# Dilated attention at the end of a two-block transformer kernel: three banks to a class, one bank for the transposes

### What does this kernel compute?

```
idx = q_pos - offsets * dil[head]              # 129 offsets; dil = 1, 1, 4, 4, 16, 16
z   = einsum(q, k[idx]) * HEAD_DIM ** -0.5     # HEAD_DIM = 64
z   = where(idx >= 0, z, -inf)
p   = exp(z - max(z)); denom = sum(p)
o   = einsum(p, v[idx]) / denom
lse = max(z) + log(denom)
y_c = o * softmax(lse over the three groups)
y   = concat(y_a, y_b, y_c) @ w_out
```

### What does the change do?

The logits of a class lie in three neighbouring banks, 3 to 5 for even classes and 0 to 2 for odd ones; the second unit begins at column 768, and the middle bank holds the near keys of both. The transposes of a class go through bank 6 alone in three phases: four far blocks of the first unit, four of the second, and the four near blocks of both, each with a copy behind it. All results of a class go to bank 7. The logits of the next class come behind the first phase of a class. Both maxima of a class are awaited before the first exponential. Class 0's logits, maxima and first exponential are placed ahead of the last steps of stick-breaking attention, and the high and low part of its last pair (pair_hi, pair_lo) ahead of the second exponential and the sums. The order of the products in a class, and the mask of the near keys (twice as wide), are changed too.

```diff
-        BANKS_Z, BANKS_T, BANK_C = (0, 3), 5, (7, 2)
+        BANKS_Z, BANK_T, BANK_C = (3, 0), 6, 7
+        def unit(u):
+            first = BANKS_Z[u // 2 % 2] * S + u % 2 * (S + 2 * P)
+            return PS[:, first:first + S + 2 * P]
...
 ScalarE
             def class_hi(r):
-                act.wait_ge(s_co, 2 * r + 2)
+                act.wait_ge(s_co, r + 1)
...
             def window_exp(u):
+                act.wait_ge(s_cm, u // 2 * 2 + 2)
                 if u >= 4:
-                    act.wait_ge(s_ct, u - 3)
-                act.wait_ge(s_cm, u + 1)
+                    act.wait_ge(s_ct, 3 * (u // 2) - 3)
...
             for b in range(len(BESIDE), BLOCKS_B + 3):
+                if b == BLOCKS_B + 2:
+                    window_exp(0)
                 stick(b)
...
-            window_exp(0)
+            pair_hi(B_HEADS // 2 - 1)
             window_exp(1)
             window_norm(0)
             window_norm(1)
-            pair_hi(B_HEADS // 2 - 1)
             for r in range(1, 4):
                 for u in (2 * r, 2 * r + 1):
                     window_exp(u)
                 for u in (2 * r, 2 * r + 1):
                     window_norm(u)
-                if r >= 2:
-                    class_hi(r - 2)
-            class_hi(2)
+                class_hi(r - 1)
             class_hi(3)
...
 VectorE
+                if b == BLOCKS_B + 1:
+                    window_max(0)
+                    window_max(1)
+            pair_lo(B_HEADS // 2 - 1)
             window_sum(0)
             window_sum(1)
-            pair_lo(B_HEADS // 2 - 1)
             for r in range(4):
+                window_copy(r, 0)
                 if r < 3:
                     window_max(2 * r + 2)
                     window_max(2 * r + 3)
-                window_copy(2 * r)
+                window_copy(r, 1)
                 if r < 3:
                     window_sum(2 * r + 2)
-                window_copy(2 * r + 1)
+                window_copy(r, 2)
                 if r < 3:
                     window_sum(2 * r + 3)
-                if r >= 2:
-                    class_lo(r - 2)
-            class_lo(2)
+                if r > 0:
+                    class_lo(r - 1)
             class_lo(3)
...
 TensorE
+                near_keys(0, 1)
+                far_keys(1)
+                near_keys(0, 2).then_inc(s_near, 1)
+                far_keys(0).then_inc(s_cz, 1)
+                pe.wait_ge(s_near, r + 1)
+                near_keys(1, 1)
+                near_keys(1, 2).then_inc(s_cz, 1)
...
-                if b == BLOCKS_B + 2:
+                if b == BLOCKS_B + 1:
+                    suffix_sums(b - 3)
                     pe.wait_ge(s_qk, 1 + HEADS // 2 + 2 * (C_W // P))
                     pe.wait_ge(s_in["mask"], 16)
                     pe.wait_ge(s_zb, BLOCKS_B)
-                    pe.wait_ge(s_y2l, 4)
+                    window_logits(0)
+                    values(b - 4)
+                    continue
                 stick(b)
-                if b == BLOCKS_B + 2:
-                    window_logits(0)
...
+            def window_turn(r, part):
+                if part < 2:
+                    pe.wait_ge(s_cn, 2 * r + part + 1)
+                if r + part > 0:
+                    pe.wait_ge(s_cc, 3 * r + part)
+                for n in range(4):
...
             def window_values(r):
-                pe.wait_ge(s_cc, 2 * r + 2)
-                pe.wait_ge(s_y2l, 4 + r)
+                pe.wait_ge(s_cc, 3 * r + 3)
+                pe.wait_ge(s_y2l, 5 + r)
...
             for r in range(4):
+                window_turn(r, 0)
                 if r < 3:
-                    pe.wait_ge(s_cp, 2 * r + 2)
+                    pe.wait_ge(s_y2l, 5)
+                    if r > 0:
+                        pe.wait_ge(s_cp, 2 * r)
                     window_logits(r + 1)
-                window_turn(2 * r)
+                window_turn(r, 1)
                 if r > 0:
                     window_values(r - 1)
-                window_turn(2 * r + 1)
+                window_turn(r, 2)
             window_values(3)
```

More of the change, by code:

```diff
@@ L204, in build @@
         WS = sb("WS", [P, GROUPS, P], F32, st)
-        MK = sb("MK", [P, 4 * S + 2 * P], BF16, st)
+        MK = sb("MK", [P, 5 * S], BF16, st)
         st2 = ExitStack()
@@ L224, in build @@
         PC += [sb(f"PC{i}", [P, S + 2 * P], F32, st2) for i in (2, 3)]
-        PCT = [sb(f"PCT{i}", [P, S + 2 * P], F32, st2) for i in range(4)]
+        PCT = sb("PCT", [P, 4, S + 2 * P], F32, st2)
         st2.close()
@@ L312, in build @@
         s_cz = sem("s_cz")
+        s_near = sem("s_near")
         s_cm = sem("s_cm")
@@ L384, in both @@
             return PS[:, banks[0] * S:(banks[1] + 1) * S].rearrange("p (c s) -> p c s", s=S)[:, :, a:b]
-        BANKS_Z, BANKS_T, BANK_C = (0, 3), 5, (7, 2)
-        def two_banks(first):
-            return PS[:, first * S:first * S + S + 2 * P]
+        BANKS_Z, BANK_T, BANK_C = (3, 0), 6, 7
+        def unit(u):
+            first = BANKS_Z[u // 2 % 2] * S + u % 2 * (S + 2 * P)
+            return PS[:, first:first + S + 2 * P]
         PAIR_END = [4 * c + 3 for c in range(B_HEADS // 2)]
@@ L818, in class_hi @@
             def class_hi(r):
-                act.wait_ge(s_co, 2 * r + 2)
+                act.wait_ge(s_co, r + 1)
                 nc.scalar.activation(XH[:, 5:8, r::4],
-                                     ps[BANK_C[r % 2]][:, 0:3 * P].rearrange("p (c q) -> p c q", c=3),
+                                     ps[BANK_C][:, 0:3 * P].rearrange("p (c q) -> p c q", c=3),
                                      ACT.Copy).then_inc(s_y2h, 1)
             def window_exp(u):
+                act.wait_ge(s_cm, u // 2 * 2 + 2)
                 if u >= 4:
-                    act.wait_ge(s_ct, u - 3)
-                act.wait_ge(s_cm, u + 1)
-                nc.scalar.activation(PC[u % 4][:, :], two_banks(BANKS_Z[u % 2]), ACT.Exp, bias=cstat[:, 1, u:u + 1],
+                    act.wait_ge(s_ct, 3 * (u // 2) - 3)
+                nc.scalar.activation(PC[u % 4][:, :], unit(u), ACT.Exp, bias=cstat[:, 1, u:u + 1],
                                      accum_out=cstat[:, 2, u:u + 1]).then_inc(s_cp, 1)
@@ L1386, in class_lo @@
                 dve.wait_ge(s_y2h, 5 + r + 1)
-                v.tensor_tensor(XL[:, 5:8, r::4], ps[BANK_C[r % 2]][:, 0:3 * P].rearrange("p (c q) -> p c q", c=3),
+                v.tensor_tensor(XL[:, 5:8, r::4], ps[BANK_C][:, 0:3 * P].rearrange("p (c q) -> p c q", c=3),
                                 f32(XH[:, 5:8, r::4]), ALU.subtract).then_inc(s_y2l, 1)
             def window_max(u):
-                dve.wait_ge(s_cz, u + 1)
-                ch.link(v.reduce_max(cstat[:, 0, u:u + 1], two_banks(BANKS_Z[u % 2]), AX_X))
+                dve.wait_ge(s_cz, u // 2 * 2 + 2)
+                ch.link(v.reduce_max(cstat[:, 0, u:u + 1], unit(u), AX_X))
                 v.tensor_scalar(cstat[:, 1, u:u + 1], cstat[:, 0, u:u + 1], -1.0, None, ALU.mult)\
@@ L1398, in window_sum, with window_copy @@
                 v.reciprocal(cstat[:, 3, u:u + 1], cstat[:, 2, u:u + 1]).then_inc(s_crs, 1)
[L1400 to L1404, removed]
+            def window_copy(r, part):
+                dve.wait_ge(s_ct, 3 * r + part + 1)
+                if part == 0 and r >= 2:
+                    dve.wait_ge(s_co, r - 1)
+                u = r % 2 * 2
+                if part < 2:
+                    dst, src = PCT[:, u + part, 0:S], ps[BANK_T]
+                else:
+                    dst, src = PCT[:, u:u + 2, S:S + 2 * P], ps[BANK_T].rearrange("p (h s) -> p h s", h=2)
+                v.tensor_copy(dst, src).then_inc(s_cc, 1)
             for b in range(len(BESIDE) + 1, BLOCKS_B + 3):
@@ L1413, in _ @@
                             .then_inc(s_y2l, 1)
-            window_max(0)
-            window_max(1)
+                if b == BLOCKS_B + 1:
+                    window_max(0)
+                    window_max(1)
+            pair_lo(B_HEADS // 2 - 1)
             window_sum(0)
             window_sum(1)
-            pair_lo(B_HEADS // 2 - 1)
             for r in range(4):
+                window_copy(r, 0)
                 if r < 3:
@@ L1793, in window_logits, with far_keys, near_keys @@
             def window_logits(r):
-                for first in BANKS_Z:
-                    mm(ps[first], mask16[:, 0, :], MK[:, r * S:(r + 1) * S], start=True, stop=False,
+                first = BANKS_Z[r % 2]
+                for bank, mask in ((first, r), (first + 1, 4), (first + 2, r)):
+                    mm(ps[bank], mask16[:, 0, :], MK[:, mask * S:(mask + 1) * S], start=True, stop=False,
                        skip_group_check=True)
[L1798 to L1810, removed]
+                def far_keys(h):
+                    return mm(ps[first + 2 * h], FT[h * HD:(h + 1) * HD, 0, r::4], FT[h * HD:(h + 1) * HD, 3, :],
+                              start=False, stop=True, skip_group_check=True)
+                def near_keys(h, g):
```

(47 more changed lines are left out.)

### What did one profiled run look like?

The page is one execution under the profiler, slowest core; times in us unless marked ns, Lnnn a source line. Parts: engine busy times, 40 slices in busy tenths (PEclk is TensorE's granted clock), DMA queues, the critical chain, the costliest instruction groups (busy, mean ns, idle before and its releaser), DMA issues.

```text
span 1787.6 us, 21953 instructions
## 1 busy us (share of the span) xinstructions
PE 1725.0 (96%) x7798; PEld 1394.4 (78%) x7798; DVE 1128.6 (63%) x1438; ACT 684.8 (38%) x919; POOL 395.9 (22%) x170
## 2 busy tenths in 40 slices
PE   7999999999999899999999999999888899999997
PEld 6888788888887766778888888788547788888886
DVE  5566777776666865577777766574755577777222
ACT  4123444444324335444444322431553444444221
POOL 3444100001444330210000144444202200000343
PEclk9999999999999999999999999999999899999999
DMA  4233222233653220132222366322101222222331
GB/s 183 94 110 103 94 94 94 97 101 121 245 206 123 84 71 1 49 108 102 94 94 94 129 234 211 122 95 83 59 1 36 71 100 100 94 94 94 106 107 71
DMA packets 52042, 186.25 MB, mean 104 GB/s; under 512 B 5776, under 2 KB 5904, under 8 KB 51984
## 3 DMA queue, kind: packets, MB, share of 16 engines
q1 hardware_dynamic: 50832, 182.47, 30.0%
q10 hardware_dynamic: 1152, 2.99, 0.5%
HBM read 183.35 MB, written 2.10 MB: 104 GB/s over the span
## 4 chain that ended last, share of the span: by engine, by line
PE 88%; DVE 8%; ACT 2%; issue 1%; DMA 0%; POOL 0%; DVEq 0%; ACTq 0%; SPq 0%
PE ps L1469 27%; PE ps L1471 27%; PE ps L1470 27%; DVE RAB L1068 1%; PE ps L1682 1%; PE ps L1776 1%; PE ps L1689 1%; DVE stat L1180 1%; DVE acc L880 1%; PE ps L1708 0%; PE ps L1774 0%; DVE QXL L891 0%; DVE cstat L1392 0%; PE ps L1757 0%; DVE rb L884 0%
## 5 line engine op out<-in xcount | busy, mean ns | idle before, releaser
L495 POOL TENSOR_TENSOR WL<-raw,WH 128x1024 fp32r<-128x1024 f32 x157 | 384.8, 2451 | 1343.9 <-ACT WH L544 1343.9
L1469 PE MATMUL ps<-XH,WH 128*128 128x512 f32 x1496 | 588.0, 393 | 16.5 <-DVE XL L891 9.7
L1470 PE MATMUL ps<-XL,WH 128*128 128x512 f32 x1496 | 584.3, 391 | 0.0
L1471 PE MATMUL ps<-XH,WL 128*128 128x512 f32 x1496 | 584.0, 390 | 0.0
L544 ACT ACTIVATE WH<-raw 128x1024 fp32r<-128x1024 f32 x291 | 308.4, 1060 | 590.9 <-PE ps L1471 554.6
L1469 PEld LDWEIGHTS ps<-XH,WH 128*128 128x128 f32 x1496 | 282.2, 189 | 79.8 <-POOL WL L495 9.7
L1470 PEld LDWEIGHTS ps<-XL,WH 128*128 128x128 f32 x1496 | 282.3, 189 | 59.1 <-issue 1.0
L1471 PEld LDWEIGHTS ps<-XH,WL 128*128 128x128 f32 x1496 | 282.2, 189 | 59.0
L1471 PE MATMUL ps<-HH,WL 128*128 128x512 f32 x528 | 205.4, 389 | 0.0
L1469 PE MATMUL ps<-HH,WH 128*128 128x512 f32 x528 | 205.4, 389 | 0.0
L1470 PE MATMUL ps<-HL,WH 128*128 128x512 f32 x528 | 205.4, 389 | 0.0
(11 more groups left out here) (262 smaller groups left out, 1904.5 us busy)
## 6 DMA issues: line engine op xcount, KB each, us to landing
raw<-w_tiles SPq DMA_DIRECT2D x291, 512.0 KB, 3.2
ada<-ada_tiles SPq DMA_DIRECT2D x32, 512.0 KB, 5.4
trig<-ada_tiles SPq DMA_DIRECT2D x16, 512.0 KB, 6.9
out_x<-X SPq DMA_DIRECT2D x8, 256.0 KB, 2.0
X<-x_in SPq DMA_DIRECT2D x2, 512.0 KB, 8.7
X<-x_in ACTq DMA_DIRECT2D x2, 512.0 KB, 8.3
RAB<-c_in SPq DMA_DIRECT2D x2, 512.0 KB, 4.4
MK<-mask_in ACTq DMA_DIRECT2D x1, 576.0 KB, 5.0
```

The lines of the kernel that those rows point to most:

```text
L495: nc.gpsimd.tensor_tensor(WL[k % SPL][:, :], raw[:, k, :], f32(WH[k % SPL][:, :]), ALU.subtract).then_inc(s_lo, 1)
L1469: mm(bank, h, xh, start=first, stop=False)
L1470: mm(bank, h, xl, start=False, stop=False)
L1471: return mm(bank, lo, xh, start=False, stop=last)
```

### How fast was the old version?

| | |
|---|---|
| time, median of 3 runs | 1791.67 us (1790.66 to 1792.41) |
| profiled execution, its own time | 1789.32 us |
| span of its profile | 1787.6 us |
| granted TensorE clock, mean | 0.987 |
| TensorE matmul, busy | 1725.0 us (96%) |
| VectorE, busy | 1128.6 us (63%) |
| ScalarE, busy | 684.8 us (38%) |
| chain that ended last | PE 88%, DVE 8%, ACT 2%, issue 1% |

### What happened to the run time?

The edit hardly moved the run time (+0.49%).

The changed kernel took 1797.25 us (median of 6 runs, 1795.78 to 1800.24), the kernel before 1789.55 us (median of 6, 1787.05 to 1792.41): a ratio of 1.0049, 95% interval 1.0037 to 1.0061, or 8.8 us more (the two medians lie 7.7 us apart). The forecast was 1797 us.

What follows compares the result with a forecast made beforehand. Nothing was taken as saturated: a loop of short TensorE, VectorE and ScalarE steps counts one to one. Rounds and tail +2.7 us and clock +2.5 us gave about +5 us: 1797 us, between 1792 and 1802 in 8 of 10 cases.

Steps and rivals of the forecast that it cites:

- the serial round: Classes 1 to 3: next logits wait for this class's scaling and transposes, so each class takes about 8.7 us.
- the split of a result: On ScalarE from class 2 on: comes due before the next exponential and delays it 0.84 us, making the round 9.5 us.
- a loss of 0.1 and 1.8 us: The two rounds between the masks of classes 1, 2 and 3: new 8.7 and 9.5 us against old 8.6 and 7.7.
- 1.9, nothing and 0.8 us, 2.7 in all: Stage's added time: 0.1 and 1.8 us in the rounds, nothing from class 0's early logits, 0.8 us before the tail.
- The clock, +2.5 us: TensorE idles more each round; lower clock costs logits and transposes up to 2 us a class, half taken over three classes.
- the sum of +5 us: Whole kernel: +2.7 us from rounds and tail plus +2.5 us from the clock, about +5 us, giving 1797 us.
- Class 0's early logits, counted as nothing: Start of the stage: no gain, as they delay the last stick-breaking block, whose values still hold up the second exponential.
- The logits at 2.96 us: Each class's round: time from first mask to first maximum, taken as 2.96 us from the old kernel's trace.
- The other side, 1789 us: Rival: class 1's 2.31 us wait goes, clock stays up, rounds shorten by a microsecond: 1789 us; no chance of its own given.

### Why was the prediction right in time and direction and wrong in several of its terms?

**The measured outcome and its main cause.** The changed kernel is 0.49% slower (interval 0.37 to 0.61%), 8.8 us by this ratio. In the profiled executions the loss lies in the dilated-attention stage, here from the split of the second stick-breaking pair to the first product of the output projection: it went from 46.57 to 54.72 us. The main cause is a longer path through each class of queries. The logits of a class stand behind the first transposes of the class before, so that logits, two maxima, two exponentials, a scaling and the transposes follow one another and the second set of logit banks is never used ahead of time. In the old layout this move alone, with nothing else of the change, made the kernel 0.43% slower (0.29 to 0.58%) and the stage 7.0 us longer. The rest of the change costs too: with the logits put back in front of the transposes in the changed kernel, it was still 0.25% slower than the old one (0.15 to 0.35%) and its stage 4.6 us longer. The two don't add up: 7.0 and 4.6 us alone, 8.2 us together.

**The direction and the serial round: right.** The prediction said that one class becomes one serial round (from the masks of a class to those of the next), and the chain of the changed kernel has just these links in the first of its rounds. In the next the split of a result stands in front of the exponentials, as the prediction had it; it waits for the value products, which stand on the chain there in place of the maxima. With the clock held at its upper level by products of no use in TensorE's waits the first round took 8.91 us, where the prediction's sum was 8.7; the next one took 9.35 us, where it had 9.5 with the split of a result in front of the exponential. The split cost 0.4 us there, not 0.84.

**What was subtracted from it: wrong.** The prediction took the old rounds as the trace showed them, 8.6 and 7.7 us, and found a loss of 0.1 and 1.8 us. Those rounds already held time at the clock's lower level (granted clock 0.72 and 0.86), the new ones were summed at the upper. With its waits filled in the same way the old kernel's round is 6.84 us. Like against like, the two rounds lose 4.6 us (18.26 against 13.68), the way to class 1's logits 1.3 us and the way from class 3's to the output projection 1.8 us: 7.7 us, where the prediction had 1.9, nothing and 0.8 us, 2.7 in all.

**The clock, +2.5 us: wrong.** It was counted as new. The changed kernel does lose 5.7 us of its stage to the lower level (54.72 against 49.00 us with filled waits), but the old kernel lost 5.3 us to it as well (46.57 against 41.30). The times of the whole kernels say the same: filling the waits takes 0.36% from the changed kernel and 0.35% from the old one. By the stages the change added 0.4 us. So one term was 5.0 us too small and the other 2.1 us too large, and the sum of +5 us stood closer to the 8.8 than its parts deserve. That the forecast of 1797 us met the measured 1797.25 us so closely is luck once more: it was counted from 1791.67 us, the median of the first three runs of the old kernel, and the median of all six is 1789.55 us. On the clock the Trainium skill ("TensorE: Matmul & The Clock Gate", section "HAM oscillation — how this bites in real kernels") says that an engine whose short bursts are parted by waits falls back to the lower rate again and again; the trace agrees, with 0.86 and 0.81 in the stages that wait and 1.00 in the same stages with the waits filled. The page's example waits for DMA; in these two stages TensorE waited for ScalarE and VectorE, 2.46 us at most.

**Class 0's early logits, counted as nothing: they gave nothing, but what follows them cost.** The early logits, maxima and exponential gave nothing back, as forecast. But class 1's logits came 1.7 us later than before, since they now also wait for class 0's scaling and transposes; with the logits put back in front of the transposes this part was 0.25 us shorter than before.

**The logits at 2.96 us, as in the old kernel: too short.** At the full clock they took 3.43 us, because the near keys of both units share a bank now and the second unit's must wait for the first's. Putting both far keys ahead of them made it worse: the near keys then took 2.43 us instead of 1.08, and the kernel was 0.84% slower than before (0.63 to 1.05%), at a granted clock of 0.72 in the stage. The Trainium skill ("PSUM — Partial Sum Buffer", section "PSUM bank collisions raise a hardware error") says that products of different row tiles may not write the same bank at one time and that software must keep them apart; the wait that the change puts between the near keys of the two units (s_near) does so, and 2.43 against 1.08 us is what it costs here when nothing runs beside it.

**The other side, 1789 us: it did not come.** It asked that TensorE's wait ahead of class 1 go away, the clock stay up, and regrouped products and smaller transposes shorten each round. The wait ahead of class 1 stayed (2.46 us, on the scaling), and even with the clock at 1.00 the changed kernel was 0.13% slower (0.03 to 0.22%) than the old kernel at its own clock.

**What remains open.** At the full clock, with the logits back in front, 5.4 us of the 7.7 stay in the stage. The rounds hold 2.2 of them and the way to the output projection 3.3. By the times of the whole kernels still less comes back: the loss against the old kernel with filled waits, estimated as the quotient of the ratios, is 0.42% with the logits in front (1.0007 by 0.9965) and 0.48% with them behind (1.0013 by 0.9965), and the intervals of 1.0007 and 1.0013 overlap. So in the new layout, at the full clock, what the place of the logits costs by itself is not clear of the noise. The trace shows the other links (one more transpose phase and copy through the single bank, the longer logits, both maxima ahead of the first exponential), but none of these was taken away by itself; their shares are argued, not shown. Part of the 5.4 us can also come from VectorE, which in this run still copied the first phase's transposes ahead of the maxima, though that phase now came behind the logits: the first maximum began 4.63 us behind the masks, and 3.43 us where the logits stand behind the transposes.

### What carries over to other kernels?

A second set of buffers buys nothing if the program order of one engine puts the work that would use it behind the last result of the set in use: follow one round from an engine's first instruction to the same instruction of the next round before counting any gain. And when a stage that waits a lot is compared with its new form, put both at the same clock first: the old durations may hold time at the lower level, and a sum of upper-level durations set against them is too hopeful. Where a change has several parts, put each into the old kernel as well as taking it out of the new one: here the logits' place cost 7.0 us of the stage in the old layout, and taking it back in the new one regained 3.6 us, since the rest of the change lengthened the same path. Where a short stage of TensorE waits on other engines, filling its waits with products of no use is a change of a few lines that can be tried by itself: here it made the old kernel 0.35% faster (0.23 to 0.46%).

### What did the runs show of the hardware that was not expected?

A stage that was taken for one held up by other engines lost 5.3 of its 46.6 us to the clock: the kernel before waited 2.31 us ahead of class 1, and class 1's logits then took 4.05 us (1325.91 to 1329.96 us) where class 0's had taken 2.96. With that wait filled by seven products of 128x512, which cut it to 0.69 us, and the others filled too, they took 2.95 us (1327.16 to 1330.11 us), and the granted clock of the whole stage was 1.00.

The near keys of a class, eight matmul instructions over 64 rows each, took 1.08 us where the units, on the two halves of the rows, wrote two banks in turn, and 2.43 us where both wrote one bank, one unit after the other.
